# Loading x in slices and modulating the next pass's x ahead of the down projection, in a four-pass decoder layer

## The chip, the cores and the metric

One Trainium2 chip, all eight cores. Each core runs the same program on its own share of the batch: one prompt of 2048 positions and 16 sample sequences of 8 positions each. The metric is device microseconds of the slowest core.

## The reference

One layer of a hybrid decoder trunk, for a prompt group and a sample group that share the weights. D_MODEL is 1024, D_FF is 2816, there are 8 heads of 128.

```python
mod = silu(c) @ w_ada + b_ada                    # per sequence, not per position
sh1, sc1, g1, sh2, sc2, g2 = split(mod)
u = x * (1 + sc1) + sh1
z = u @ w_in                                     # pool | q | f | i | out gate | gate A | gate B
y_pool = pool_mixer(z_pool)                      # trailing-window means, per-group map
y_hgrn = hgrn2_mixer(z_q, z_f, z_i, z_og)        # gated recurrence per head, chunkwise
merged = sigmoid(z_ga) * (y_pool @ w_a) + sigmoid(z_gb) * (y_hgrn @ w_b)
x = layer_norm(ALPHA * x + g1 * (merged @ w_out))
h = x * (1 + sc2) + sh2
x = layer_norm(ALPHA * x + g2 * ((silu(h @ w_gate) * (h @ w_up)) @ w_down))
```

So x is used twice: for u, at the head of the layer, and in the residual sum behind the output projection.

## The kernel before

**Layout.** Activations are kept transposed: 128 partitions by 8 blocks of 128 channels, positions along the free axis. The positions are worked through in four passes (`for ps_ in range(NPASS)`, line 479) of 512 prompt positions; the last pass also carries the 128 sample positions (columns 512 to 639 of each tile). All weights are loaded again in every pass.

**A pass, in program order.** (1) The load of x into XT (lines 498 to 500): one transfer of 2 MB, in the last pass a second one of 512 KB for the sample positions. (2) u into UT, block by block on VectorE (lines 501 to 505). (3) Four pairs of heads (lines 657 to 664), each a projection and a chunkwise recurrence; in pass 0 the rest of the modulation vectors follows (line 671). (4) The pooling mixer (676 to 712). (5) The merge of both mixers (715 to 733). (6) The output projection with the residual sum into X1 (735 to 745), which reads XT a second time. (7) A layer normalization in place and the modulated input HT of the feed-forward part (746 to 755); HT is the same memory as UT. (8) Gate and up products, 22 blocks, into AT (758 to 769). (9) The down projection, 8 blocks of 22 matmuls each, summed into X1 (770 to 782). (10) The second layer normalization (783 to 786) and the store of y from X1 (787 to 788).

**Order and waits.** Each engine runs its instructions in program order. The helper class Trk (lines 47 to 176) records for every operation the tiles it reads and writes, as tokens, and emits semaphore waits ahead of the instruction. All DMAs are issued by SyncE in program order (line 98), and a DMA that must wait holds up all DMAs behind it. A DMA that writes a token waits for the last write of that token and for all its readers, so two loads on one token run one behind the other. `fence` (line 337) is a one-element write on VectorE that counts as a write of all the tokens it is given, and so waits for their readers.

**Weights.** A unit is 1 MB (2048 columns of 128 partitions, in float32; 704 KB for the down projection, 512 KB for w_a). A unit is loaded into one of two staging buffers, and ScalarE casts it to bf16 into one of six buffers:

```python
 391        def _load(ap, nel):
 394            s_, st = STG[i % 2], tSTG[i % 2]
 395            b, bt = WBF[i % 6], tWBF[i % 6]
 396            K.dma(s_[:, :nel], ap, st, True)
 397            ACT(b[:, :nel], s_[:, :nel], AF.Copy, r=[st], w=[bt])
```

`next_unit` (line 403) hands out the units in the order of a list and stays two units ahead in program order. The list of a pass is put up only at the head of that pass (`sched(seq)`, line 495), so no unit of a pass is issued before the store of the y of the pass before. In the down projection each block takes two units (lines 771 and 772), and the first two units of that stage have been asked for while the last gate and up units are handed out.

The places where x is read:

```python
 502                TS(UT[:, k, 0:512], XT[:, k, 0:512], mcol(8 + k), mcol(k), ALU.mult, ALU.add, r=[tXT, tMODT], w=[tUT])
 742                            STT(X1[:, j, 0:512], pm[:, :512], mcol(16 + j), XT[:, j, 0:512], ALU.mult, ALU.add, r=[tpm, tMODT, tXT], w=[tX1])
```

For the sample positions two VectorE products and sums by block stand beside each (lines 504, 505, 744, 745), with a row of TM as scratch.

Of the kernel before, what the change touches and what calls it, by code (L numbers as in the profile page):

```python
# [6 lines left out]
F32 = mybir.dt.float32  # L7
BF16 = mybir.dt.bfloat16
AF = mybir.ActivationFunctionType
ALU = mybir.AluOpType  # L10
# [5 lines left out]
TL = 640  # L16
NPASS = 4
# [161 lines left out]
def build_nc():  # L179
# [3 lines left out]
    d_xT = din("xT", [128, 8, 2176])  # L183
# [22 lines left out]
    with es:  # L206
        K = Trk(nc)
        T = K.tok
# [5 lines left out]
        def carve_at(off, nel, dt):  # L214
            nb = nel * (2 if dt == BF16 else 4)
            assert off % 4 == 0
            a = arena[:, off // 4:(off + nb + 3) // 4]
            if dt == BF16:
                a = a.bitcast(BF16)[:, :nel]
            return a  # L220

        def carve(nel, dt):
            off = apos[0]
            nb = (nel * (2 if dt == BF16 else 4) + 63) // 64 * 64
            apos[0] += nb
            assert apos[0] <= ARENA_F * 4, "arena overflow"
            return carve_at(off, nel, dt)

        v3 = lambda a, n0: a.rearrange("p (a b) -> p a b", a=n0)
        UT = v3(carve(8 * TL, BF16), 8); tUT = T("UT")  # L230
        HT = UT; tHT = T("HT")
        X1 = v3(carve(8 * TL, F32), 8); tX1 = T("X1")
        XT = v3(carve(8 * TL, F32), 8); tXT = T("XT")
        at_off = apos[0]
        AT = v3(carve(22 * TL, BF16), 22); tAT = T("AT")
        apos[0] = at_off
# [56 lines left out]
        TM = [carve(512, F32) for _ in range(2)]; tTM = [T("TM%d" % i) for i in range(2)]  # L293
# [43 lines left out]
        def fence(toks):  # L337
            K.op("dve", lambda e: e.memset(DUMMY[:, 0:1], 0.0), (), list(toks) + [tDUM])

        def TS(out, in0, s1, s2, op0, op1=None, r=(), w=(), eng="dve"):  # L340
            if op1 is None:
                K.op(eng, lambda e: e.tensor_scalar(out=out, in0=in0, scalar1=s1, scalar2=None, op0=op0), r, w)  # L342
            else:
                K.op(eng, lambda e: e.tensor_scalar(out=out, in0=in0, scalar1=s1, scalar2=s2, op0=op0, op1=op1), r, w)  # L344

        def TT(out, in0, in1, op, r=(), w=(), eng="dve"):
            K.op(eng, lambda e: e.tensor_tensor(out=out, in0=in0, in1=in1, op=op), r, w)  # L347

        def STT(out, in0, sc, in1, op0, op1, r=(), w=()):
            K.op("dve", lambda e: e.scalar_tensor_tensor(out=out, in0=in0, scalar=sc, in1=in1, op0=op0, op1=op1), r, w)  # L350
# [101 lines left out]
        def mcol(pk):  # L452
            return MODT[:, pk, 0:1]

        def mrow(pk):
            return MODT[:, pk, 1:17].unsqueeze(2).to_broadcast([128, 16, 8])

        s3 = lambda a: a.rearrange("p (a b) -> p a b", a=16)
# [17 lines left out]

        mctr = [0]

        for ps_ in range(NPASS):
            last = ps_ == NPASS - 1  # L480
            base = ps_ * 512
            tgs = [(0, 512, False)] + ([(512, 128, True)] if last else [])
            seq = []
            for h in range(8):
                seq += [(d_win[2 + 2 * h], 2048), (d_win[3 + 2 * h], 2048)]
            if ps_ == 0:
                seq += [(d_wada[u], 2048) for u in range(8, 24)]
            seq += [(d_win[0], 2048), (d_win[1], 2048)]
            for u in range(4):
# [4 lines left out]
            seq += [(d_wd[u], 1408) for u in range(16)]  # L494
            sched(seq)

            fence([tUT, tHT])
            K.dma(XT[:, :, 0:512], d_xT[:, :, base:base + 512], tXT, True)
            if last:
                K.dma(XT[:, :, 512:640], d_xT[:, :, 2048:2176], tXT, True)  # L500
            for k in range(8):
                TS(UT[:, k, 0:512], XT[:, k, 0:512], mcol(8 + k), mcol(k), ALU.mult, ALU.add, r=[tXT, tMODT], w=[tUT])
                if last:
                    TT(s3(TM[0][:, 0:128]), s3(XT[:, k, 512:640]), mrow(8 + k), ALU.mult, r=[tXT, tMODT], w=[tTM[0]])
                    TT(s3(UT[:, k, 512:640]), s3(TM[0][:, 0:128]), mrow(k), ALU.add, r=[tTM[0], tMODT], w=[tUT])
            fence(ln_toks + hg_toks + [tAT, tYHG, tMRG, tYPOOL])
            pnb[0] = 4

# [167 lines left out]
            for g in range(4):  # L676
                if g % 2 == 0:
                    pw_, tpw = next_unit(); pw = v3(pw_, 8)
                w = 2 << g
# [35 lines left out]
            for u in range(4):  # L715
# [4 lines left out]
                for jj in range(2):  # L720
                    j = 2 * u + jj
# [13 lines left out]
            for u in range(4):  # L735
                wo_, two = next_unit(); wo = v3(wo_, 8)
                for jj in range(2):
                    j = 2 * u + jj
                    for (c0, n, is_s) in tgs:
                        pm, tpm = proj(wo, two, 8, jj * 128, MRG, tMRG, c0, n)  # L740
                        if not is_s:
                            STT(X1[:, j, 0:512], pm[:, :512], mcol(16 + j), XT[:, j, 0:512], ALU.mult, ALU.add, r=[tpm, tMODT, tXT], w=[tX1])
                        else:
                            TT(s3(TM[0][:, 0:128]), s3(pm[:, 0:128]), mrow(16 + j), ALU.mult, r=[tpm, tMODT], w=[tTM[0]])
                            TT(X1[:, j, 512:640], TM[0][:, 0:128], XT[:, j, 512:640], ALU.add, r=[tTM[0], tXT], w=[tX1])
            fence([tUT, tHT])
            for (c0, n, is_s) in tgs:
                layer_norm_inplace(c0, n)
# [9 lines left out]
            for u in range(11):  # L758
                wg_, twg = next_unit(); wg = v3(wg_, 8)
                wu_, twu = next_unit(); wu = v3(wu_, 8)  # L760
                for jj in range(2):
                    fc = 2 * u + jj
                    for (c0, n, is_s) in tgs:
                        pg, tpg = proj(wg, twg, 8, jj * 128, HT, tHT, c0, n)
                        pu, tpu = proj(wu, twu, 8, jj * 128, HT, tHT, c0, n)
                        mctr[0] += 1
                        i2 = mctr[0] % 4
                        ACT(TA[i2][:, :n], pg[:, :n], AF.Silu, r=[tpg], w=[tTA[i2]])
                        TT(AT[:, fc, c0:c0 + n], TA[i2][:, :n], pu[:, :n], ALU.mult, r=[tTA[i2], tpu], w=[tAT])
            for j in range(8):  # L770
                wda_, twda = next_unit(); wda = v3(wda_[:, :1408], 11)
                wdb_, twdb = next_unit(); wdb = v3(wdb_[:, :1408], 11)
                for (c0, n, is_s) in tgs:
                    pd, tpd = pbank()
                    for kc in range(22):
                        wv, wt = (wda, twda) if kc < 11 else (wdb, twdb)
                        MM(pd[:, :n], wv[:, kc % 11, :], AT[:, kc, c0:c0 + n], kc == 0, kc == 21, r=[wt, tAT], w=[tpd])
                    if not is_s:
                        STT(X1[:, j, 0:512], pd[:, :512], mcol(40 + j), X1[:, j, 0:512], ALU.mult, ALU.add, r=[tpd, tMODT, tX1], w=[tX1])
                    else:  # L780
                        TT(s3(TM[0][:, 0:128]), s3(pd[:, 0:128]), mrow(40 + j), ALU.mult, r=[tpd, tMODT], w=[tTM[0]])
                        TT(X1[:, j, 512:640], TM[0][:, 0:128], X1[:, j, 512:640], ALU.add, r=[tTM[0], tX1], w=[tX1])
# [118 lines left out]
```

How the kernel before makes its waits and increments, by code:

```python
        def run(e, name):  # L138
            seen = {}
            for o in ops[name]:
                for d in o.deps:
                    if d[0] == "e":
                        sem, val, key = esem[d[1].eng], d[1].val, d[1].eng
                    else:
                        sem, val, key = d[1].dsem, d[2], id(d[1])
                    if seen.get(key, 0) >= val:
                        continue
                    e.wait_ge(sem, val)
                    seen[key] = val
                if o.fn is None:
                    continue
                ins = o.fn(e)
                if o.dtok is not None:
                    ins.then_inc(o.dtok.dsem, 16)
                elif o.inc:
                    ins.then_inc(esem[name], 1)
```

## Time and profile before

| | us |
|---|---|
| median of three runs | 2909.83 |
| the three runs | 2928.37, 2853.04, 2909.83 |
| the profiled execution, its own time | 2854.14 |
| its span, slowest core (core 7) | 2852.3 |
| spans of the eight cores | 2808.9 to 2852.3 |
| busy: TensorE, ScalarE, VectorE | 1420.3, 1055.8, 974.1 |
| mean granted TensorE clock, core 7 | 0.717 |

The profile and all rows below are of core 7. Times count from the start of its span. PE is TensorE, ACT ScalarE, DVE VectorE, SP (SPq for its queue) SyncE; the operations stand under the line of the helper that records them (L359 a matmul, L354 and L356 an activation, L344 and L342 a tensor-scalar operation, L347 a tensor-tensor operation, L350 a scalar-tensor-tensor operation, L338 a fence, L101 a DMA issue), and all tiles in SBUF have the one name arena. A DMA is named by the tensor in device memory: xT is x, yT is y, win, wg, wu, wd, wo, wa the weights. The granted clock is a share of 2.4 GHz; 0.5 is the lower of its two levels.

### The profile page before, as it was taken

The numbers are of one execution on the slowest core, as the hardware profiler recorded it, in microseconds if no ns is written. First come the engines' busy times: TensorE is split into PE (matmuls) and PEld (weight loads), VectorE is DVE, ScalarE is ACT, GpSimd is POOL, SyncE is SP. The second block draws the span as 40 slices with busy tenths as digits, with TensorE's granted clock in tenths as the row PEclk, the third lists the DMA queues.
The fourth block names the chain that finished last, engine by engine and source line by source line (L and its number), as shares of the span: only waits on it lengthen the run. The fifth ranks groups of instructions, "written<-read, shape, count | busy, mean of one in ns | idle before, by whom it ended". The sixth has DMA issues, their size and how long they took to land.

```text
span 2852.3 us, 27987 instructions; the slowest of 8 cores (2808.9 to 2852.3 us)
## 1 busy us (share of the span) xinstructions
PE 1420.3 (50%) x8148; PEld 690.3 (24%) x8148; DVE 974.1 (34%) x2293; ACT 1055.8 (37%) x1270; POOL 228.5 (8%) x212
## 2 busy tenths in 40 slices
PE   2434266691444574943353739813424422463893
PEld 1222122340222222411221213302212210132451
DVE  1444212314344314133434141145454362115325
ACT  3434433552443244523442435512323211233452
POOL 0111000000111010000111100001121120010000
PEclk9666577896666687975665869955656655687897
DMA  7211644573311252734220526551211312441461
GB/s 244 89 60 61 242 139 148 175 247 122 120 60 52 81 193 104 263 105 162 89 82 30 174 99 235 193 169 30 89 50 69 118 30 52 88 163 62 175 224 64
DMA packets 97476, 353.13 MB, mean 124 GB/s; under 512 B 23216, under 2 KB 42928, under 8 KB 65584
## 3 DMA queue, kind: packets, MB, share of 16 engines
q1 hardware_dynamic: 97328, 351.36, 36.8%
q8 instruction: 68, 1.11, 0.2%
q14 instruction: 80, 0.66, 0.1%
HBM read 332.99 MB, written 18.35 MB: 123 GB/s over the span
## 4 chain that ended last, share of the span: by engine, by line
DMA 25%; PE 23%; DVE 17%; ACT 14%; issue 14%; POOL 5%; SPq 1%; DVEq 1%; ACTq 0%; POOLq 0%
PE PS L359 22%; ACT arena L354 12%; DMA arena<-win 9%; DVE arena L347 7%; DMA arena<-wu 6%; POOL arena L347 5%; DVE arena L350 4%; DMA arena<-wd 4%; DVE arena L365 3%; DMA arena<-wada 2%; ACT arena L356 2%; DVE arena L344 2%; DMA arena<-spT 1%; SPq L101 1%; DMA arena<-wo 1%
## 5 line engine op out<-in xcount | busy, mean ns | idle before, releaser
L359 PE MATMUL PS<-arena 128*128 128x512 bf16 (+5 forms) x8012 | 1407.0, 337 | 1416.4 <-POOL arena L347 368.2
L359 PEld LDWEIGHTS PS<-arena 128*128 128x128 bf16 (+1 forms) x8012 | 676.1, 107 | 2146.0 <-issue 1742.6
L354 ACT ACTIVATE arena<-arena 128x128 bf16<-128x128 f32 (+5 forms) x647 | 732.3, 1151 | 852.1 <-DMA arena<-win 355.9
L354 ACT ACTIVATE arena<-PS 128x512 f32<-128x512 f32 (+4 forms) x490 | 245.4, 528 | 746.2 <-PE PS L359 440.6
L347 POOL TENSOR_TENSOR arena<-arena 128x512 bf16<-128x512 f32 (+4 forms) x208 | 228.3, 1111 | 2342.3 <-DVE arena L347 1414.1
L347 DVE TENSOR_TENSOR arena<-arena 128x4 f32<-128x4 f32 (+11 forms) x525 | 261.5, 501 | 69.9 <-ACT arena L354 34.7
L350 DVE SCALAR_TENSOR_TENSOR arena<-arena,PS 128x128 f32<-128x128 f32 (+1 forms) x336 | 127.9, 406 | 396.8 <-ACT arena L354 304.6
L347 DVE TENSOR_TENSOR arena<-arena,PS 128x512 bf16<-128x512 f32 (+3 forms) x182 | 113.2, 622 | 403.0 <-PE PS L359 212.1
L365 DVE TENSOR_TENSOR_SCAN arena<-arena 128x64 f32<-128x64 f32 (+1 forms) x384 | 92.2, 264 | 300.1 <-ACT arena L356 273.7
L356 ACT ACTIVATE arena<-arena 128x512 f32<-128x512 f32 (+2 forms) x112 | 85.6, 764 | 113.3 <-DVE arena L344 107.1
L350 DVE SCALAR_TENSOR_TENSOR arena<-PS,arena 128x512 f32<-128x512 f32 x74 | 54.2, 732 | 203.7 <-PE PS L359 203.7
L385 DVE RECIPROCAL arena<-arena 128x512 f32<-128x512 f32 (+1 forms) x40 | 112.3, 2840 | 0.4
L344 DVE TENSOR_SCALAR arena<-arena 128x512 f32<-128x512 f32 (+7 forms) x165 | 69.0, 418 | 107.6 <-DMA arena<-xT 61.5
L350 DVE SCALAR_TENSOR_TENSOR arena<-arena 128x4 f32<-128x4 f32 (+4 forms) x210 | 79.2, 379 | 22.5 <-DVE arena L347 3.3
L347 DVE TENSOR_TENSOR arena<-PS,arena 128x512 bf16<-128x512 f32 (+2 forms) x56 | 29.1, 519 | 76.4 <-PE PS L359 75.0
L342 DVE TENSOR_SCALAR arena<-PS 128x4 f32<-128x4 f32 (+3 forms) x50 | 12.5, 251 | 121.9 <-PE PS L359 121.9
L354 ACT ACTIVATE arena<-PS,arena 128x512 bf16<-128x512 f32 (+1 forms) x20 | 12.5, 623 | 60.6 <-PE PS L359 60.2
L368 DVE COPY arena<-arena 128x16 f32<-128x16 f32 x32 | 5.6, 174 | 83.4 <-ACT arena L354 82.1
L342 DVE TENSOR_SCALAR arena<-PS,arena 128x17 f32<-128x17 f32 x48 | 11.3, 235 | 62.0 <-PE PS L359 58.2
L342 DVE TENSOR_SCALAR arena<-arena 128x4 f32<-128x4 f32 (+7 forms) x115 | 24.4, 225 | 7.3
L362 PE MATMUL PS<-arena 128*128 128x128 bf16 x136 | 22.5, 310 | 0.0
L362 PEld LDWEIGHTS PS<-arena 128*128 128x128 bf16 x136 | 15.8, 146 | 0.1
(8 smaller groups left out, 12.9 us busy)
## 6 DMA issues: line engine op xcount, KB each, us to landing
arena<-win SPq DMA_DIRECT2D x104, 1024.0 KB, 6.0
arena<-wg SPq DMA_DIRECT2D x44, 1024.0 KB, 5.7
arena<-wu SPq DMA_DIRECT2D x44, 1024.0 KB, 6.1
arena<-wd SPq DMA_DIRECT2D x64, 704.0 KB, 4.6
arena<-wada SPq DMA_DIRECT2D x24, 1024.0 KB, 6.3
arena<-wb SPq DMA_DIRECT2D x16, 1024.0 KB, 6.4
arena<-wo SPq DMA_DIRECT2D x16, 1024.0 KB, 5.6
arena<-xT SPq DMA_DIRECT2D x4, 2048.0 KB, 15.8
```

The costliest lines, as they stand in the source:

```text
L101: o = Op(q, lambda e: e.dma_start(out=out, in_=in_))
L342: K.op(eng, lambda e: e.tensor_scalar(out=out, in0=in0, scalar1=s1, scalar2=None, op0=op0), r, w)
L344: K.op(eng, lambda e: e.tensor_scalar(out=out, in0=in0, scalar1=s1, scalar2=s2, op0=op0, op1=op1), r, w)
L347: K.op(eng, lambda e: e.tensor_tensor(out=out, in0=in0, in1=in1, op=op), r, w)
L350: K.op("dve", lambda e: e.scalar_tensor_tensor(out=out, in0=in0, scalar=sc, in1=in1, op0=op0, op1=op1), r, w)
L354: K.op("act", lambda e: e.activation(out=out, in_=in_, func=func, scale=scale), r, w)
L356: K.op("act", lambda e: e.activation(out=out, in_=in_, func=func, scale=scale, bias=bias), r, w)
L359: K.op("pe", lambda e: e.matmul(out, lhsT=lhsT, rhs=rhs, start=start, stop=stop), r, w)
L362: K.op("pe", lambda e: e.transpose(out=out, in_=in_, identity=IDB), r, w)
L365: K.op("dve", lambda e: e.tensor_tensor_scan(out=out, data0=d0, data1=d1, initial=1.0, op0=ALU.mult, op1=ALU.add), r, w)
L368: K.op(eng, lambda e: e.tensor_copy(out=out, in_=in_), r, w)
L385: K.op("dve", lambda e: e.reciprocal(out=out, in_=in_), r, w)
```

## The change

XT, 20 KB per partition, is taken out and three rotating slices XS of one block (640 positions) come in. A slice is loaded by a function of its own, `load_x_chunk`: one DMA of 256 KB, and for the last pass a second one of 64 KB on the same token. u is computed by another, `phase1`, which loads block by block and modulates. It is called for pass 0 at the head of the loop, and for each further pass between the gate and up products and the down projection of the pass before. The residual sum behind the output projection loads its block of x again. The list of weights moves into a function, `sched_pass`, called where the list was put up before; the list is the same.

```diff
-        XT = v3(carve(8 * TL, F32), 8); tXT = T("XT")
+        XS = [carve(TL, F32) for _ in range(3)]; tXS = [T("XS%d" % i) for i in range(3)]
...
+        def load_x_chunk(k, q):
+            i = xctr[0] % 3
+            xctr[0] += 1
+            K.dma(XS[i][:, 0:512], d_xT[:, k, q * 512:(q + 1) * 512], tXS[i], True)
+            if q == NPASS - 1:
+                K.dma(XS[i][:, 512:640], d_xT[:, k, 2048:2176], tXS[i], True)
+            return XS[i], tXS[i]
+
+        def phase1(q):
+            fence([tUT, tHT])
+            for k in range(8):
+                xs_k, txs = load_x_chunk(k, q)
+                TS(UT[:, k, 0:512], xs_k[:, 0:512], mcol(8 + k), mcol(k), ALU.mult, ALU.add, r=[txs, tMODT], w=[tUT])
+                if q == NPASS - 1:
+                    TT(s3(TM[0][:, 0:128]), s3(xs_k[:, 512:640]), mrow(8 + k), ALU.mult, r=[txs, tMODT], w=[tTM[0]])
+                    TT(s3(UT[:, k, 512:640]), s3(TM[0][:, 0:128]), mrow(k), ALU.add, r=[tTM[0], tMODT], w=[tUT])
...
-            fence([tUT, tHT])
-            K.dma(XT[:, :, 0:512], d_xT[:, :, base:base + 512], tXT, True)
-            if last:
-                K.dma(XT[:, :, 512:640], d_xT[:, :, 2048:2176], tXT, True)
-            for k in range(8):
-                TS(UT[:, k, 0:512], XT[:, k, 0:512], mcol(8 + k), mcol(k), ALU.mult, ALU.add, r=[tXT, tMODT], w=[tUT])
...
+            sched_pass(ps_)
+
+            if ps_ == 0:
+                phase1(0)
             fence(ln_toks + hg_toks + [tAT, tYHG, tMRG, tYPOOL])
...
                         if not is_s:
-                            STT(X1[:, j, 0:512], pm[:, :512], mcol(16 + j), XT[:, j, 0:512], ALU.mult, ALU.add, r=[tpm, tMODT, tXT], w=[tX1])
+                            xs_j, txs_j = load_x_chunk(j, ps_)
+                            STT(X1[:, j, 0:512], pm[:, :512], mcol(16 + j), xs_j[:, 0:512], ALU.mult, ALU.add, r=[tpm, tMODT, txs_j], w=[tX1])
                         else:
                             TT(s3(TM[0][:, 0:128]), s3(pm[:, 0:128]), mrow(16 + j), ALU.mult, r=[tpm, tMODT], w=[tTM[0]])
-                            TT(X1[:, j, 512:640], TM[0][:, 0:128], XT[:, j, 512:640], ALU.add, r=[tTM[0], tXT], w=[tX1])
+                            TT(X1[:, j, 512:640], TM[0][:, 0:128], xs_j[:, 512:640], ALU.add, r=[tTM[0], txs_j], w=[tX1])
...
+            if not last:
+                phase1(ps_ + 1)
             for j in range(8):
                 wda_, twda = next_unit(); wda = v3(wda_[:, :1408], 11)
```

## Rows read from the trace of the kernel before

**Rows 1.** The page, chain that ended last: shares of the span by engine.

```profile
DMA 25%; PE 23%; DVE 17%; ACT 14%; issue 14%; POOL 5%; SPq 1%; DVEq 1%; ACTq 0%; POOLq 0%
```

**Rows 2.** Stage table: stretch, length, busy by engine, granted clock, DMA share, GB/s.

```profile
604.00:649.00 45.00, 40.75 (x176) 17.12 (x176) 5.61 (x9) 18.91 (x14) 0.00 (x0) 0.96 0.65 205
649.00:706.00 57.00, 5.38 (x17) 1.84 (x18) 27.81 (x37) 9.14 (x4) 0.00 (x0) 0.60 0.34 111
```

**Rows 3.** List of waits, whole span: total us, times, longest us.

```profile
ACT arena L354 <- DMA arena<-wd: 95.1, 58, 3.4
...
DVE arena L344 <- DMA arena<-xT: 61.5, 4, 21.0
```

**Rows 4.** Pieces of the chain, down projection of pass 0: start, duration, what.

```profile
601.94 4.10 DMA arena<-wd
...
644.48 1.39 ACT arena L354
...
646.00 2.55 PE PS L359 x11
```

**Rows 5.** Timeline between passes 0 and 1: start, duration, instruction, idle before and releaser.

```profile
683.03 0.61 SPq L101 DMA_DIRECT2D yT<-arena  x1
...
700.67 5.13 DVE L344 TENSOR_SCALAR arena<-arena 128x512 bf16<-128x512 f32 x8 [17.71 <-DMA arena<-xT]
703.48 1.91 ACT L354 ACTIVATE arena<-arena 128x2048 bf16<-128x2048 f32 x1 [46.80 <-DMA arena<-win]
...
705.95 3.57 PE L359 MATMUL PS<-arena 128*128 128x512 bf16 x8 [47.23 <-DVE arena L338]
```

**Rows 6.** DMA issues from 680 to 730: count, KB each, us to landing.

```profile
arena<-win SPq DMA_DIRECT2D x8, 1024.0 KB, 6.0
yT<-arena SPq DMA_DIRECT2D x1, 2048.0 KB, 9.2
arena<-xT SPq DMA_DIRECT2D x1, 2048.0 KB, 16.8
```

**Rows 7.** Timeline between passes 2 and 3, SyncE's queue and ScalarE.

```profile
1880.57 15.58 SPq L101 DMA_DIRECT2D arena<-xT  x2
...
1903.37 1.91 ACT L354 ACTIVATE arena<-arena 128x2048 bf16<-128x2048 f32 x1 [49.93 <-DMA arena<-win]
```

**Rows 8.** Timeline around the start of the down projection, passes 0 and 2.

```profile
598.32 0.33 SPq L101 DMA_DIRECT2D arena<-wd  x1
...
602.59 1.48 DVE L347 TENSOR_TENSOR arena<-arena,PS 128x512 bf16<-128x512 f32 x2 [4.85 <-ACT arena L354]
...
1793.57 0.33 SPq L101 DMA_DIRECT2D arena<-wd  x1
1796.15 0.33 SPq L101 DMA_DIRECT2D arena<-wd  x1
```

**Rows 9.** DMA issues of the whole span: count, KB each, median us to landing.

```profile
arena<-wa SPq DMA_DIRECT2D x16, 512.0 KB, 3.6
...
nhp<-arena SPq DMA_DIRECT2D x8, 64.0 KB, 1.7
...
arena<-wpg SPq DMA_DIRECT2D x1, 256.0 KB, 4.5
```

**Rows 10.** Timeline of the output projection, pass 0 and pass 3.

```profile
462.54 0.33 SPq L101 DMA_DIRECT2D arena<-wg  x1
...
463.32 16.64 PE L359 MATMUL PS<-arena 128*128 128x512 bf16 x64 [3.45 <-POOL arena L347]
...
2575.20 0.75 DVE L350 SCALAR_TENSOR_TENSOR arena<-PS,arena 128x512 f32<-128x512 f32 x1 [4.57 <-PE PS L359]
...
2591.46 0.29 DVE L347 TENSOR_TENSOR arena<-arena 128x128 f32<-128x128 f32 x1
```

**Rows 11.** Timeline of the start: modulation vectors ready, first cast of pass 0.

```profile
43.11 0.23 DVE L342 TENSOR_SCALAR arena<-arena 128x136 f32<-128x136 f32 x1
...
51.18 1.91 ACT L354 ACTIVATE arena<-arena 128x2048 bf16<-128x2048 f32 x1 [9.55 <-DMA arena<-win]
```

More of the change, by code:

```diff
@@ L477, in build_nc, with sched_pass @@
         mctr = [0]
[L479 to L482, printed above, removed]
+        xctr = [0]
+        def load_x_chunk(k, q):
[13 more added lines that the diff above has]
+                    TT(s3(UT[:, k, 512:640]), s3(TM[0][:, 0:128]), mrow(k), ALU.add, r=[tTM[0], tMODT], w=[tUT])
+        def sched_pass(q_):
             seq = []
@@ L485, in build_nc @@
                 seq += [(d_win[2 + 2 * h], 2048), (d_win[3 + 2 * h], 2048)]
-            if ps_ == 0:
+            if q_ == 0:
                 seq += [(d_wada[u], 2048) for u in range(8, 24)]
@@ L495, in build_nc @@
             sched(seq)
-            fence([tUT, tHT])
-            K.dma(XT[:, :, 0:512], d_xT[:, :, base:base + 512], tXT, True)
-            if last:
-                K.dma(XT[:, :, 512:640], d_xT[:, :, 2048:2176], tXT, True)
-            for k in range(8):
-                TS(UT[:, k, 0:512], XT[:, k, 0:512], mcol(8 + k), mcol(k), ALU.mult, ALU.add, r=[tXT, tMODT], w=[tUT])
-                if last:
-                    TT(s3(TM[0][:, 0:128]), s3(XT[:, k, 512:640]), mrow(8 + k), ALU.mult, r=[tXT, tMODT], w=[tTM[0]])
-                    TT(s3(UT[:, k, 512:640]), s3(TM[0][:, 0:128]), mrow(k), ALU.add, r=[tTM[0], tMODT], w=[tUT])
+        for ps_ in range(NPASS):
+            last = ps_ == NPASS - 1
+            base = ps_ * 512
+            tgs = [(0, 512, False)] + ([(512, 128, True)] if last else [])
+            sched_pass(ps_)
+            if ps_ == 0:
+                phase1(0)
             fence(ln_toks + hg_toks + [tAT, tYHG, tMRG, tYPOOL])
```

## The prediction

> **What bounds the kernel now.** First the chain that ended last, by engine [rows 1]: no engine holds more than a quarter of the span, so shares of busy time say little and each stage must be read by itself. Then the table by stage [rows 2]: the stage of the down projection of pass 0 (604 to 649 us) has TensorE at its high clock level (0.96 granted) and the DMA engines at 0.65, while the stretch from its end to the first matmul of pass 1 (649 to 706 us) has 5.4 us of TensorE work in 57 us. These are the two stages that the change touches. The list of waits [rows 3] says what they wait for: ScalarE, which casts each weight unit, waited 58 times and 95.1 us in all for units of the down projection, and VectorE waited 61.5 us, four times, for x. The pieces of the chain [rows 4] show the order in the down projection: load, cast, load, cast. Unit 3 is issued at 601.94, the last cast (unit 15) ends at 645.87, the last eleven matmuls run 646.00 to 648.55. That is 43.9 us for 14 units, 3.14 us each, against 2.55 us that TensorE needs for one. So this stage runs at the pace of load and cast through two staging buffers; a load that is issued late makes the stage end late.
>
> The pass boundary is read from the timeline [rows 5] and the landing times [rows 6]. The store of y is issued at 683.03 and lands 9.2 us later, at 692.2; the load of x is issued at 683.74, lands after 16.8 us at 700.5, that is 8.3 us behind the store. The first weight unit is cast at 703.48, 2.9 us behind x; VectorE modulates x from 700.67 to 705.8, and the first matmul starts at 705.95, at the end of both. So both ways out of the boundary, weights and u, queue behind the 2 MB of x.
>
> **The change, part by part.** The sum is made against the profiled execution's 2854.1 us (its span is 2852.3); the three runs shown lie at 2853 to 2928 with a median of 2910, so it stands 2% below the median and at the fast end.
>
> *1. Boundaries (gain).* The x load leaves the queue between the store of y and the first weights. By the order of landing above, the first unit then lands 2.9 us behind the store, at 695.1 instead of 703.4: 8.3 us. The modulation, 8 instructions in 5.13 us [rows 5], leaves the path as well, since u is ready; what is late next is the cast of unit 0, then the loads of units 2 to 5, which each wait for a cast and move up with it. Two boundaries: -16.6. Before pass 3 the gain is larger: there two x loads share one token, the second waits on SyncE for the first, and no weight is issued until both are out, 15.58 us from 1880.57; the first cast is at 1903.37 [rows 7]. With store and weight alone the unit would land at 1879.9 + 9.2 + 2.9 = 1892.0, a gain of 11.3. Together -28. Bounds: -15 (the store's writes and the weights get in each other's way) to -40 (12 to 14 each, if the store too gets faster beside fewer reads).
>
> *2. Down projection of passes 0 and 1 (loss).* The eight slices stand in SyncE's queue between units 1 and 2 of the down projection. Slices 0 to 2 have free buffers. Slice 3 waits for the modulation of slice 0, which waits for the fence, that is for the last product of the gate stage: it ends at 602.59 + 1.48 = 604.1 [rows 8]. Behind the waiting slice stand units 2 and 3, which were issued at 598.32 and 601.94 [rows 4, 8]. Modulation steps take 0.64 us each (5.13 / 8). So slice 3 goes out at 604.9; with a landing time L it is modulated at 604.9 + L + 0.6, slice 6 follows, slice 7 0.4 us later, unit 2 at 609.4 and unit 3 at 609.8 for L = 3.0: 11 and 8 us late. Both then travel together behind two slices (about 1 us) and their casts queue. Since the stage is paced by this chain, the delay of about 10.5 us reaches its end: +21 for two passes. TensorE itself has units 0 and 1 (5 us of work) to start with and then waits.
>
> L is not in the trace. The only load of that size took 4.5 us, at the start behind other loads; 64 KB took 1.7 and 512 KB 3.6 us [rows 9], which by size gives 2.5. SyncE's queue is nearly empty here, so I lean to the second: L = 3.0, ends 1.7 and 4.5. (At these ends the two passes lose 16 or 28 us.) The Trainium skill, DMA: Bandwidth & Descriptors, section Anatomy of one DMA, gives for another issuing path about 2.0 us fixed plus the bytes at 436 GB/s, by which a slice is an estimated 2.6 us; the whole sum below would then be some 8 us smaller. No run here shows it yet, and both rows of other sizes lie close to it.
>
> *3. Down projection of pass 2 (loss).* Here each slice of pass 3 is two loads on one token. As at the third boundary [rows 7], the second waits on SyncE until the first has landed. Eight slices thus go through one by one, with the rest of the queue behind. Slice 0 is issued after unit 1 (1793.57 [rows 8]), lands behind it at about 1799; seven more at L + 0.45 = 3.45 make 24; unit 2 goes out at 1823 instead of 1796.15 [rows 8]. Units 2 and 3 are 27 and 24 us late, the stage's end about 25. Ends by L: +16 and +41. VectorE's two small products per slice hide in this.
>
> *4. Second use of x, after the output projection.* Slices are loaded again beside the weights of that stage. In passes 0 to 2 the 64 matmuls take 16.64 us, 2.1 per block; block j + 3 comes 6 us after block j has freed its buffer, more than L. The first gate unit, now issued at 462.54 [rows 10], waits for block 0's sum instead (about 468), but is needed only after the normalization. Slices 4 and 6 stand behind a 1 MB gate or up unit and come just in time or about 1 us late: +0.5 a pass, +1.5, ends 0 and +9. The cover is the time from buffer to block; without it each late slice costs up to L.
> In pass 3 each slice again blocks SyncE until its first part is there. Slice 3 can go when block 0 is through (2575.20 plus 1.35 for the sum and its sample part [rows 10], 2576.5). Five slices at 3.45, two of them with a 1 MB unit of 6.0 us [rows 6] in front (+3 each), and 1.7 for the last small part: 2601.5, and the last sums end at 2602.8 where they now end at 2591.46 + 0.29 [rows 10]: +11. Ends +3 and +19.
>
> *5. Start.* The first weights of pass 0 now stand behind slice 7, and slice 3 behind the modulation of slice 0, which waits for the modulation vectors, ready at 43.3 [rows 11]. Slice 3 goes out at 44.1, slice 6 after it has landed and been modulated at 47.8, slice 7 and the first weight by 48.7; with the 6.0 us that a unit takes [rows 6] it lands at 54.7, and its cast starts some 3 us after the present 51.18 [rows 11]: +3, ends 0 and +6.
>
> *What costs nothing.* The eight modulation steps in the down projection run while VectorE is idle there (it works 5.6 of 45 us, [rows 2]). The extra traffic (2176 x 1024 x 4 bytes read a second time, 8.9 MB) counts only where it stands in front of a weight, above.
>
> Sum: -28 + 21 + 25 + 1.5 + 11 + 3 = +33.5. So 2854.1 + 33.5 = 2888 us, 1.2% slower, which lies inside the 2% (57 us) that a measurement of this kernel can tell from no change.
>
> **The rivals.**
> *A. The late weights are caught up.* If the down projection has slack that the chain hides (loads run ahead once SyncE is free), terms 2 and 3 shrink to the bytes that they add, about 2 MB each at the stage's 205 GB/s [rows 2], half of it unseen: 5 a pass instead of 10.5, 10.5 and 25. Sum -28 + 15 + 1.5 + 11 + 3 = +2, or 2856, and with the best ends of the other terms -40 + 15 + 0 + 3 + 0 = -22, or 2832: not slower. For it: 45 us of stage at 0.65 of the DMA engines. Against: 14 units at a steady 3.14 us, with ScalarE waiting 58 times.
> *B. SyncE's serial slices cost more.* With L = 4.5, as the one load of this size took [rows 9], term 2 is 28, term 3 is 41, term 4 is 28, the start 6 and the boundaries give 23: +80, 2934 us, slower by 2.8%. It decides from L = 4.0 on. For it: all eight cores load at once here. Against: rows of 512 KB at 3.6.
> *C. TensorE's clock falls.* When it stands idle in the down projection and then works in short bursts, it may stay at the low level (1.2 of 2.4 GHz). The matmuls at the start of pass 1 take 3.57 / 8 = 446 ns [rows 5] against 2.55 / 11 = 232 ns [rows 4]; one unit would take 4.9 us, more than the 3.14 of its load, or 25 us a stage: +75 on top, 2963 us. The Trainium skill, TensorE: Matmul & The Clock Gate, section HAM oscillation, says that waits for loads between short bursts throw the clock back each time. Against: in the present stage bursts of 2.55 us with gaps stand at 0.96 [rows 2].
> *D. The hoist does not do what it says:* if something else (the store of y, the casts) sets the first matmul, the boundaries give 15 or less and all losses stand: +46, 2900 us. For it: the weights too stand behind the store of y, before and after. Against: x and the first weight land one behind the other [rows 5, 6].
>
> **How the numbers follow.** Forecast 0.57, A 0.19, B 0.12, C 0.04, D 0.08. The forecast's own range, by L from 2.4 to 3.8, is about 2870 to 2910. The range reaches down to half of A and up beyond B: 2845 to 2950. Slower by over 2%: B and C, 0.16; faster by over 2% needs 57 us where only 28 to 40 can be won: 0.03; within 2%: 0.81.
>
> **What would show it.** Right: TensorE idle for 39 us before the first matmul of pass 1 instead of 47 [rows 5]; the third boundary about 11 shorter; in the down projection a hole of 5 us after the first 22 matmuls in passes 0 and 1 and of some 18 in pass 2, the stage 55 us long and 70; SyncE waiting for the first part of a slice in both stages of doubled slices; the last pass's output projection 30 us instead of 20. Wrong: unit 2 of the down projection issued near its old place, a stage of 45 us in spite of a late unit 2, or granted clock under 0.8 there.

## The result and the profile after

| | us |
|---|---|
| before, median of 10 runs | 2856.95 (2845.81 to 2928.37) |
| changed kernel, median of 10 runs | 2928.37 (2902.49 to 2977.24) |
| ratio of the times, with its 95% interval | 1.0166 [1.0131, 1.0202] |
| the profiled execution, its own time | 2908.01 |
| its span, slowest core (core 5) | 2906.3 |
| spans of the eight cores | 2881.0 to 2906.3 |

The ratio leaves out, on both sides, executions in which one die ran at a lower clock, so it is not the quotient of the two medians. It is +47 us on 2854 (37 to 58). The forecast was +33.5. The change costs time, the interval is clear of zero, and its upper end just crosses 2%. All rows of after below are of core 5, and those of an experiment are of that run's slowest core.

The chain by engine says as little as before [rows 1]: DMA 26%, PE 22%, no other over 17%.

The stage table, down projection of pass 0 and the stretch up to the first matmul of pass 1 (columns as in [rows 2]):

```profile
611.00:671.00 60.00, 44.73 (x176) 17.57 (x174) 10.15 (x16) 19.41 (x15) 0.00 (x0) 0.89 0.59 191
671.00:719.00 48.00, 6.33 (x17) 2.06 (x18) 22.97 (x27) 8.89 (x3) 0.00 (x0) 0.55 0.27 85
```

The first stretch has the 176 matmuls of [rows 2] in 60 us instead of 45; the second is 48 us instead of 57. The two stages that the change touches moved against each other, and the loss is the larger part.

The list of waits answers [rows 3]:

```profile
ACT arena L354 <- DMA arena<-wd: 151.7, 58, 26.7
...
DVE arena L350 <- DMA arena<-xT: 36.0, 15, 6.1
...
DVE arena L344 <- DMA arena<-xT: 27.5, 18, 3.4
```

VectorE's wait for x ahead of the modulation fell from 61.5 to 27.5 us. But ScalarE now waits 151.7 us for units of the down projection instead of 95.1, as many times, and one of these waits lasts 26.7 us where the longest was 3.4. The second line is new: the residual sum (L350) waits for its slice. Where the long waits come from is seen in the same list for SyncE's own queue:

```profile
SPq L148 <- DVE arena L344: 75.6, 17, 45.7
SPq L148 <- DMA arena<-xT: 74.9, 29, 5.9
...
SPq L148 <- DVE arena L350: 50.1, 14, 12.8
```

L350 is the residual sum, which reads a slice: its 50.1 us are waits for a slice buffer. L344 is the modulation, but also the last step of a normalization: 60.0 of the 75.6 us are the two stores of y at the end, which waited 61.3 us in the kernel before, and only 15.6 us, in 15 waits, are for a slice buffer. In the middle line 16 of the 29 waits, 52 us of the 74.9, are in the two stages of doubled slices, where the second load on one token waits for the first; the others are loads into a buffer whose slice is still landing. All DMAs behind such a wait stand too.

The timeline from the gate stage of pass 0 to the first matmul of pass 1 answers [rows 5] and [rows 8]:

```profile
602.90 13.07 SPq L101 DMA_DIRECT2D arena<-xT  x8
...
610.88 6.60 PE L359 MATMUL PS<-arena 128*128 128x512 bf16 x22 [2.94 <-DVE arena L338]
...
614.31 0.55 DVE L344 TENSOR_SCALAR arena<-arena 128x512 bf16<-128x512 f32 x1 [1.59 <-DMA arena<-xT]
...
616.45 44.07 SPq L101 DMA_DIRECT2D arena<-wd  x14
...
623.14 1.38 ACT L354 ACTIVATE arena<-arena 128x1408 bf16<-128x1408 f32 x1 [13.65 <-DMA arena<-wd]
...
624.66 11.57 PE L359 MATMUL PS<-arena 128*128 128x512 bf16 x44 [7.19 <-ACT arena L354]
...
704.63 0.65 SPq L101 DMA_DIRECT2D yT<-arena  x1
...
716.55 1.91 ACT L354 ACTIVATE arena<-arena 128x2048 bf16<-128x2048 f32 x1 [38.57 <-DMA arena<-win]
...
718.71 3.57 PE L359 MATMUL PS<-arena 128*128 128x512 bf16 x8 [38.05 <-ACT arena L354]
```

Read it by what was queued. The eight slices hold SyncE from 602.90 to 615.97; unit 2 goes out only at 616.45, ScalarE idles 13.65 us before it casts that unit, and TensorE 7.19 us. At the pass boundary the first cast now comes 11.9 us behind the store (704.63 to 716.55) instead of 20.5, and TensorE is idle for 38.05 us instead of 47.23.

Pieces of the chain in pass 0 (answers [rows 4]):

```profile
611.48 2.66 DMA arena<-xT
...
616.94 7.85 DMA arena<-wd
...
624.87 1.39 ACT arena L354
```

Unit 3 is issued at 616.94 and lands 7.85 us later, against 4.10 in [rows 4], with unit 2 issued half a microsecond before it and two slices just ahead of both. On the mean of the eight cores and of passes 0 and 1 it is 6.8 us against 4.6.

Pieces of the chain in pass 2, where each slice has two loads on one token: the first and the last of six such steps, 3.24 us apart ((1845.70 - 1829.51) / 5), and then a weight unit.

```profile
1829.51 2.71 DMA arena<-xT
...
1845.70 2.70 DMA arena<-xT
...
1849.42 6.34 DMA arena<-wd
```

The landing times from 440 to 485 us (output projection of pass 0), then from 600 to 620 (they answer [rows 6] and [rows 9]):

```profile
arena<-xT SPq DMA_DIRECT2D x8, 256.0 KB, 6.1
...
arena<-xT SPq DMA_DIRECT2D x8, 256.0 KB, 3.0
```

So the median slice takes 3.0 us where SyncE's queue is nearly empty and 6.1 where 1 MB units travel beside it; slices 6 and 7 of that output projection take 8.2 and 7.4. The Trainium skill, DMA: Bandwidth & Descriptors, section Anatomy of one DMA, gives for another issuing path what comes to an estimated 2.6 us for a slice; the 2.7 to 3.0 on a nearly empty queue agree with it, the 6.1 do not.

The output projection, VectorE's timeline of pass 0 and pass 3 (answers [rows 10]); in each pass the sum that waits longest for its slice:

```profile
481.50 0.75 DVE L350 SCALAR_TENSOR_TENSOR arena<-PS,arena 128x512 f32<-128x512 f32 x1 [4.71 <-DMA arena<-xT]
...
2641.94 0.75 DVE L350 SCALAR_TENSOR_TENSOR arena<-PS,arena 128x512 f32<-128x512 f32 x1 [6.13 <-DMA arena<-xT]
```

The third boundary and the start, SyncE and ScalarE (answer [rows 7] and [rows 11]):

```profile
46.52 20.05 SPq L101 DMA_DIRECT2D arena<-win  x6
...
52.86 1.91 ACT L354 ACTIVATE arena<-arena 128x2048 bf16<-128x2048 f32 x1 [13.49 <-DMA arena<-win]
...
1934.16 0.55 SPq L101 DMA_DIRECT2D yT<-arena  x1
...
1946.53 1.91 ACT L354 ACTIVATE arena<-arena 128x2048 bf16<-128x2048 f32 x1 [38.99 <-DMA arena<-win]
```

At the start the first cast comes at 52.86 instead of 51.18; on the mean of the cores it is 56.1 instead of 50.0. At the third boundary it comes 12.37 us behind the store. In the kernel before, the store stands here, and its first cast at 1903.37 [rows 7], 23.46 us behind it:

```profile
1879.91 0.56 SPq L101 DMA_DIRECT2D yT<-arena  x1
```

**The terms, measured.** One core's stages scatter by some microseconds, so the same marks (the store of y, the first matmul, the first and last sum of the output projection, the last product of the gate stage, the last sum of the down projection) were read from the timelines of all eight cores in both profiled executions. Differences in us:

| term of the forecast | forecast | core 7 | mean of 8 cores |
|---|---|---|---|
| 1 boundaries, store to first sum of the output projection | -28 | -30.5 | -20.5 |
| 2 down projection, passes 0 and 1 | +21 | +26.6 | +26.0 |
| 3 down projection, pass 2 | +25 | +28.7 | +25.2 |
| 4 output projection, passes 0 to 2 | +1.5 | +7.2 | +8.0 |
| 4 output projection, pass 3 | +11 | +11.0 | +12.5 |
| 5 start, to the first sum | +3 | -0.7 | +5.2 |
| everything between | 0 | -0.8 | +2.2 |
| sum | +33.5 | +41.5 | +58.6 |

The slowest core of each execution gives +54 (2906.3 - 2852.3), the timed runs +47. At the first matmul the boundaries had given 30.1 on the mean (6.5, 7.1 and 16.5); 9.6 of it was gone by the first sum.

### The profile page after: what moved, and what is told of

It is laid out like the page before. It is cut to its first block, busy times and chain, and to the rows that moved or that the text cites. A ratio compares the mean times of both kernels' runs of the same rounds, so it can differ in the third digit from the quotient of the medians.

```text
span 2906.3 us, 28255 instructions; the slowest of 8 cores (2881.0 to 2906.3 us)
## 1 busy us (share of the span) xinstructions
PE 1445.8 (50%) x8148; PEld 695.8 (24%) x8148; DVE 972.4 (33%) x2293; ACT 1055.9 (36%) x1270; POOL 228.5 (8%) x212
## 4 chain that ended last, share of the span: by engine, by line
DMA 26%; PE 22%; DVE 17%; issue 14%; ACT 13%; POOL 5%; DVEq 1%; SPq 1%; ACTq 0%; POOLq 0%
PE PS L359 22%; ACT arena L354 11%; DMA arena<-win 8%; DVE arena L347 7%; DMA arena<-wu 6%; POOL arena L347 5%; DVE arena L350 4%; DMA arena<-wd 4%; DMA arena<-xT 3%; DVE arena L365 3%; DMA arena<-wada 2%; ACT arena L356 2%; DVE arena L344 2%; DMA arena<-spT 1%; DVEq L148 1%
## 5 line engine op out<-in xcount | busy, mean ns | idle before, releaser
L359 PE MATMUL PS<-arena 128*128 128x512 bf16 (+5 forms) x8012 | 1432.4, 340 | 1444.6 <-ACT arena L354 519.9
L350 DVE SCALAR_TENSOR_TENSOR arena<-arena,PS 128x128 f32<-128x128 f32 (+1 forms) x336 | 127.8, 406 | 396.9 <-ACT arena L354 301.2
L350 DVE SCALAR_TENSOR_TENSOR arena<-PS,arena 128x512 f32<-128x512 f32 x74 | 54.2, 732 | 241.0 <-PE PS L359 205.1
L344 DVE TENSOR_SCALAR arena<-arena 128x512 f32<-128x512 f32 (+7 forms) x165 | 69.0, 418 | 72.8 <-ACT arena L356 29.7
L350 DVE SCALAR_TENSOR_TENSOR arena<-arena 128x4 f32<-128x4 f32 (+4 forms) x210 | 79.2, 379 | 22.7 <-DVE arena L347 3.6
L342 DVE TENSOR_SCALAR arena<-PS 128x4 f32<-128x4 f32 (+3 forms) x50 | 12.5, 250 | 121.3 <-PE PS L359 121.3
L354 ACT ACTIVATE arena<-PS,arena 128x512 bf16<-128x512 f32 (+1 forms) x20 | 12.5, 624 | 60.8 <-PE PS L359 60.4
L362 PEld LDWEIGHTS PS<-arena 128*128 128x128 bf16 x136 | 15.8, 145 | 0.2 <-issue 0.2
(8 smaller groups left out, 12.9 us busy)
```

The source lines that it names most:

```text
L354: K.op("act", lambda e: e.activation(out=out, in_=in_, func=func, scale=scale), r, w)
L359: K.op("pe", lambda e: e.matmul(out, lhsT=lhsT, rhs=rhs, start=start, stop=stop), r, w)
L362: K.op("pe", lambda e: e.transpose(out=out, in_=in_, identity=IDB), r, w)
```

## The experiments

Ratios are times divided by those of the kernel before, with 95% intervals. Stage lengths are means over the eight cores, read as above: an output projection from its first to its last sum, a down projection from the gate stage's last product to its own last sum, the start from zero to the first matmul of pass 0.

**e1_sep_token: the changed kernel, with a token of its own for the sample part of a slice.**

```diff
-                K.dma(XS[i][:, 512:640], d_xT[:, k, 2048:2176], tXS[i], True)
+                K.dma(XS[i][:, 512:640], d_xT[:, k, 2048:2176], tXQ[i], True)
```

and the sample readers of a slice wait for tXQ[i].

> The changed kernel, with a token of its own for the sample part of each slice, so that SyncE no longer waits between the two loads of a slice; same bytes, same places. If the wait on SyncE is the cost: the down projection of pass 2 (mean over the cores, from the last gate product to the last sum) falls from 70.6 us to 58, as in passes 0 and 1, and the output projection of pass 3 (first to last sum) from 27.8 to 18 to 20; together 20 to 22 us less than the change, ratio to before about 1.009. If the bytes or the small transfers are the cost: both stay within 3 us, ratio 1.016.

Measured: 1.0088 [1.0048, 1.0128]. The down projection of pass 2 falls from 70.6 to 58.9 us, the output projection of pass 3 from 27.8 to 16.3; the other stages stay. SyncE's queue ahead of pass 3's modulation:

```profile
1808.27 15.92 SPq L101 DMA_DIRECT2D arena<-xT  x16
1824.34 34.25 SPq L101 DMA_DIRECT2D arena<-wd  x11
```

Sixteen loads in 15.92 us; in the changed kernel they take 28.65, from 1820.14 to 1848.79. So the shared token costs 11.7 + 11.5 = 23 us, 0.8% of the time, half of the loss, and is nearly the whole difference between a pass of term 2 and term 3.

**e2_eight_slots: e1 with eight slice buffers instead of three.**

```diff
-XS = [carve(TL, F32) for _ in range(3)]
+XS = [carve(TL, F32) for _ in range(8)]
-            i = xctr[0] % 3
+            i = xctr[0] % 8
```

> As e1, and with eight slices in place of three, so that no slice waits for a buffer: same bytes, same small transfers, same places, no wait in SyncE's queue beyond the first use. If the waits are the cost: the down projections of passes 0 to 2 go from 57 to 71 us to 47 to 50 (the 2 MB still stand in front of unit 2), the output projections come back to 12 to 13 us in passes 0 to 2 and 15 to 17 in pass 3, and the boundaries keep their gain: ratio 0.995 to 1.003. If the bytes are the cost: 1.01 or more. If the clock is the cost: granted clock in the down projection below 0.9 with matmuls at the low level throughout the stage.

Measured: 0.9992 [0.9972, 1.0012]: no loss and no gain against the kernel before. The output projections of passes 0 to 2 are back at 12.5 to 13.0 us (before: 12.4 to 12.7), that of pass 3 is at 15.8 (15.2), the start at 53.3 (52.3); the down projections are 51.4, 52.3 and 54.3 us, where 47 to 50 had been expected. SyncE's queue in pass 0:

```profile
597.28 4.09 SPq L101 DMA_DIRECT2D arena<-xT  x8
601.51 48.01 SPq L101 DMA_DIRECT2D arena<-wd  x14
```

Eight slices go out in 4.09 us with no wait, and unit 2 leaves at 601.51, ahead of the gate stage's last product as in the kernel before [rows 8]. Yet ScalarE casts it only 11.4 us later:

```profile
612.88 1.38 ACT L354 ACTIVATE arena<-arena 128x1408 bf16<-128x1408 f32 x1 [9.09 <-DMA arena<-wd]
```

On the mean of the cores and of passes 0 and 1, unit 2 is issued 2.2 us later than before against that product and lands 9.5 us behind its issue instead of 5.1. So waiting for a buffer is worth another 1%, and a part remains that is hardly a wait of SyncE: 2 MB of slices in one burst ahead of unit 2, 7 to 9 us a pass.

**e8_spread: e1, but slice j of the next pass is loaded and modulated behind block j of the down projection.**

```diff
-            if not last:
-                phase1(ps_ + 1)
             for j in range(8):
...
+                if not last:
+                    phase1(ps_ + 1, [j])
```

> As e1, three slices, but each slice of the next pass is loaded and modulated behind one block of the down projection, so that two weight units stand in SyncE's queue between two slices and no slice waits long for a buffer. If the wait is the cost: down projections of passes 0 to 2 at 45 to 50 us instead of 57 to 59, the boundaries as in the change, the output projections as in e1 (2 to 3 us more than before): ratio 0.993 to 1.000. If the place beside the down projection costs by its bytes: 53 us and more, ratio above 1.003.

Measured: 0.9968 [0.9943, 0.9992]. The down projections are 47.9, 46.6 and 47.6 us, within 2 to 3 us of before. SyncE's queue alternates between one slice and two units:

```profile
604.18 0.33 SPq L101 DMA_DIRECT2D arena<-xT  x1
606.99 3.81 SPq L101 DMA_DIRECT2D arena<-wd  x2
610.95 0.33 SPq L101 DMA_DIRECT2D arena<-xT  x1
```

The same 2 MB, with three buffers, cost a third of what they cost as a burst over eight. So most of the cost is the place in the queue; what is left, 2 to 3 us a pass, is not separated further.

**e7_one_slot: e1 with one slice buffer.** The suspected cost is made larger: every slice waits for the reader of the one before.

```diff
-XS = [carve(TL, F32) for _ in range(3)]
+XS = [carve(TL, F32) for _ in range(1)]
-            i = xctr[0] % 3
+            i = xctr[0] % 1
```

> As e1 (a token of its own for the sample part), but one slice buffer in place of three: each slice waits on SyncE for the modulation or the sum of the slice before it, so the suspected wait is about doubled, with the same bytes in the same places. If the wait is the cost: the down projections of passes 0 to 2 go from 57 to 59 us to 70 to 80 (seven times a landing of 2.7 to 3.0 and a modulation step of 0.6 behind the last gate product), the output projections of passes 0 to 2 from 15 to 28 to 36 us, that of pass 3 from 16 to 30 or more, the start 10 us longer: ratio 1.04 to 1.06. If bytes or small transfers are the cost: as e1, 1.009.

Measured: 1.0474 [1.0418, 1.0531]. Down projections 72.4, 72.1 and 74.0 us, output projections 29.0, 28.9, 29.2 and 31.7, start 72.6 (before: 52.3).

```profile
632.48 30.84 SPq L101 DMA_DIRECT2D arena<-xT  x8
663.48 41.51 SPq L101 DMA_DIRECT2D arena<-wd  x14
```

Eight slices one by one hold SyncE for 30.84 us, and the stage is 28 us longer than before. The delay of unit 2 reaches the stage's end nearly in full; next to nothing is caught up.

**e3_no_hoist: the changed kernel with the modulation back at the head of each pass.**

```diff
-            if ps_ == 0:
-                phase1(0)
+            phase1(ps_)
...
-            if not last:
-                phase1(ps_ + 1)
```

> The slices without the hoist: each pass loads and modulates its own x at its head, as before, in three rotating slices. If SyncE's order is the cost: the down projections come back to 44 to 46 us, the output projections keep their loss (2 to 3 us in passes 0 to 2, 12 in pass 3), and the boundaries get longer instead of shorter: from the store of y to the first matmul some 24 us before passes 1 and 2 (21 before the change, 14 after it) and 40 or more before pass 3, where the doubled slices go one by one (30 and 14). Sum +45 to +55 us, ratio 1.016 to 1.02. If the hoist's place beside the down projection were the cost in itself: 1.00 to 1.005.

Measured: 1.0165 [1.0126, 1.0205], the same as the whole change. The down projections are back at 44.3, 43.9 and 44.3 us (before: 44.6, 44.5, 45.4), and the boundaries, store to first matmul, are 25.8, 25.6 and 40.9 instead of 20.9, 21.1 and 30.4. The third one in SyncE's queue:

```profile
1895.95 0.55 SPq L101 DMA_DIRECT2D yT<-arena  x1
1896.60 32.24 SPq L101 DMA_DIRECT2D arena<-xT  x16
1928.99 18.77 SPq L101 DMA_DIRECT2D arena<-win  x6
```

The queue of slices is paid wherever it stands: in front of the down projection's units or in front of the next pass's. With these slices the hoist is worth nothing.

**e4_whole_tile: the hoist without the slices.** The kernel before with its tile XT and one load of 2 MB, issued for the next pass behind the output projection's last sum (XT's last reader); the modulation stands ahead of the down projection, and there is no second load of x. The sample part has its own token.

```diff
+            if not last:
+                load_x(ps_ + 1)
...
+            if not last:
+                phase1(ps_ + 1)
```

> The hoist without the slices: x stays one tile and one load (the sample part on a token of its own), issued behind the output projection of the pass before, where the DMA engines stand idle during the normalization, and modulated ahead of the down projection as in the change. No second load of x. If the gain at the boundaries is real and only the slices cost: down projection 45 us, output projections as before, boundaries as in the change (14 us to the first matmul), 20 to 28 us less than before, ratio 0.990 to 0.993. If the boundary's gain is given back later in the pass (weights late all the same): 0.998 to 1.0.

Measured: 0.9923 [0.9886, 0.996], 22 us faster than before. The down projections are 44.6, 47.3 and 44.4 us (before: 44.6, 44.5, 45.4) and the output projections as before; the boundaries fall to 14.8, 14.9 and 14.7, and at the first sum of the output projection they have given 6.2, 4.0 and 10.6, or 20.8, about what the changed kernel had (20.5). The load has the whole gate stage to land; it goes out at 472.48, and the gate and up units behind it at 473.55 and 474.06. In SyncE's queue:

```profile
472.48 0.60 SPq L101 DMA_DIRECT2D arena<-xT  x1
...
678.41 0.63 SPq L101 DMA_DIRECT2D yT<-arena  x1
```

This settles what the hoist itself gives: about 20 us (11 to 33 by the interval). What the slices cost in the changed kernel is the rest, 47 + 22, some 70 us.

In e4 the first activation on a product of pass 1 comes 35.1 us behind the store (678.41 to 713.48):

```profile
690.33 1.91 ACT L354 ACTIVATE arena<-arena 128x2048 bf16<-128x2048 f32 x1 [38.85 <-DMA arena<-win]
...
713.48 2.04 ACT L354 ACTIVATE arena<-PS 128x512 f32<-128x512 f32 x4
```

The first cast comes 11.9 us behind the store, and 23 us go by before the six units of the first pair of heads are cast. What bounds the boundary now is those units, which stand behind the store of y and cannot be asked for before it. The next two kernels take that away.

**e5_early_list: e4, with the next pass's weight list put up ahead of the down projection.**

```diff
+                sched_pass(ps_ + 1)
```

> As e4, and the list of the next pass's weights is put up ahead of the down projection, so that the first two units are loaded and cast before the normalization and only units 2 to 5 stand behind the store of y. If the queue behind the store sets the head of a pass: the first matmul follows at once on the fence, the six casts of the head end some 7 us earlier than in e4, ratio 0.983 to 0.988. If the first matmul alone counted (it moves by 14 us a boundary): 0.977. If the casts of six units at their own pace set it: 0.992 as e4.

Measured: only two executions can be compared, 2820.69 and 2806.53 us, against some 2855 to 2873 before, so there is no interval. SyncE's queue and ScalarE between passes 0 and 1:

```profile
643.23 3.71 SPq L101 DMA_DIRECT2D arena<-win  x2
687.42 0.63 SPq L101 DMA_DIRECT2D yT<-arena  x1
688.21 26.81 SPq L101 DMA_DIRECT2D arena<-win  x6
...
714.51 2.04 ACT L354 ACTIVATE arena<-PS 128x512 f32<-128x512 f32 x4
```

Two units now come before the store; the next ones still stand behind it, because the store waits in SyncE's queue for the normalization. The first activation is 27.1 us behind the store instead of 35.1. Half of that is given back: the casts of the two early units stand on ScalarE ahead of the normalization, and the store comes 37 to 38 us behind the down projection's last sum instead of 34.

**e6_store_behind: e5, with the store of y issued behind the next pass's first six units.** y stays in X1 until the units of the first two heads have been handed out (get_units of h0 and h1); X1 is next written in the output projection.

```diff
-                K.dma(o_yT[:, :, dcol:dcol + n], X1[:, :, c0:c0 + n], tX1, False)
+                if last:
+                    K.dma(o_yT[:, :, dcol:dcol + n], X1[:, :, c0:c0 + n], tX1, False)
+                else:
+                    ypend.append(base)
```

> As e5, and the store of y is issued behind the first six weight units of the next pass, so that all six are loaded and cast during the normalization, when the DMA engines and ScalarE have little to do. If SyncE's order at the boundary is what is left of it: the first gates of the recurrence follow the end of the normalization at once instead of some 33 us behind the store, 25 to 30 us less per boundary than e4, ratio 0.960 to 0.972. If the transfers of the weights disturb the normalization or the head of the pass waits for something else: 0.980 or more.

Measured: 0.9578 [0.9526, 0.963], profiled at 2741.86 us, a little better than expected and faster than both kernels. The same view:

```profile
641.01 23.06 SPq L101 DMA_DIRECT2D arena<-win  x6
686.28 0.63 SPq L101 DMA_DIRECT2D yT<-arena  x1
...
686.31 2.07 ACT L354 ACTIVATE arena<-PS 128x512 f32<-128x512 f32 x4 [11.99 <-DVE arena L338]
```

Six units are loaded while the normalization runs, and the first activation of pass 1 stands beside the store instead of 27 us behind it. Three boundaries at 27 us are 81 us; the spans of the two profiled executions differ by 79 (2818.9 to 2739.9), the two compared executions of each kernel by 71 on the mean (2813.6 to 2743.0).

## Why the prediction was right and wrong

**The mechanism was right.** Slices that wait for buffers hold SyncE's queue, the down projection's units go out late, and the stage ends later by that delay. Step by step: unit 2 was to go out 5.3 us behind the gate stage's last product (604.1 to 609.4) and went out 5.7 behind it (from 609.25 + 1.48 = 610.73 to 616.45). In pass 2 the eight slices were to take some 29 us of SyncE's queue (1793.57 to 1823) and took 28.65; term 3 was +25 and measured +25.2. The holes of TensorE were put at 5 us in passes 0 and 1 and at 18 in pass 2 and are 7.19, 6.11 and 20.22; the idle time of TensorE at the first boundary was put at 39 and is 38.05; the third boundary was to be 11 shorter and its first cast is 11.1 earlier.

**What failed was sizes, all to one side, and the reading of the sum as no difference.** These steps of the forecast were too kind:

- *"the delay of about 10.5 us reaches its end"* (term 2). It does, but it is 13.0 a pass. The step followed unit 3: 8 us late at its issue, and some 2.5 more for two units and two slices travelling together. On the mean of the cores and of passes 0 and 1 that is nearly right: its issue is 9.0 late and its cast ends 11.2 late. But unit 2, issued 12.0 late (forecast 11), has its cast end 12.4 late, and unit 4 needs the staging buffer of unit 2: its cast ends 12.1 late and that of the last unit 12.9. The stage's end follows unit 2, not unit 3.
- *"Slices 4 and 6 ... come just in time or about 1 us late: +0.5 a pass"* (term 4). It is 2.7 a pass. L = 3.0 was taken for a nearly empty queue and used in a stage where 1 MB units are in flight, where L is 6.1 and 8.2 for slice 6; the sum of block 6 then waits 4.71 us. With 8.0 the measured value lies in the range that was given, 0 to 9. The forecast had priced the units in front of a slice in pass 3, at 3 us each, and there the term held (+11, measured 12.5).
- *"the loads of units 2 to 5, which each wait for a cast and move up with it"* (term 1). At the first matmul the gain is there, 30.1 on the mean, but at the first sum it is -20.5, and e4 gives -20.8 without any slice. That core 7, from whose rows the term was read, shows -30.5 is luck: from store to first sum its three stretches took 1453.8 us together, the longest of the eight (mean 1442.9), and in the changed kernel it stands at the mean (1423.3 and 1422.4); in e8 it shows -21.4. At the third boundary the first matmul moved up by 16.5 us but the first sum by only 9.7: before, that matmul stood behind VectorE's modulation while the six units went on loading.
- *"its cast starts some 3 us after the present 51.18"* (term 5). The first cast of pass 0 comes 6.1 us later on the mean, the first sum 5.2.
- *"the 2% (57 us) that a measurement of this kernel can tell from no change"* (the last step of the sum). The interval of this measurement is 0.35% to either side. By it +1.2% can be told from none: the forecast's own sum was a loss and was put as no difference, and the loss measured is +1.66%.

**The sum.** The forecast was read from one core, and that core lost 41.5 us. On the mean of cores the boundaries give 7.5 us less, the down projection takes 5.2 more, the second use of x 8.0 more, the start 2.2 and everything between 2.2; that is the 25 us from +33.5 to +58.6. The +47 us of the timed runs lies between the core and the mean. The 2908 us of the profiled execution lies inside the range given and at the upper end of the likeliest one's own, 2870 to 2910.

**Two slips in the working** change neither the sum nor the order of the chances. The 43.9 us from the issue of unit 3 to the last cast are 13 units (3 to 15) at 3.38 us, not 14 at 3.14. And the upper end of term 3 is 25 + 7 x 1.5 = 35.5 by its own step, not 41, so that rival B would be +75, about 2929 us.

**The rivals.** *A, the late weights are caught up,* falls: in e7 slices hold the queue for 30.84 us, and the stage is 28 us longer. *B, L = 4.5 in the serial slices,* falls by the pieces of the chain: 2.7 us each, 3.24 a step. It names the right quantity in the wrong place: L was large beside the 1 MB units. *C, TensorE's clock,* falls as a price, though the clock does fall: the stage shows 0.89 instead of 0.96. The table by stretch and the bursts show where:

```profile
624.60:628.40 3.80, 3.74 (x10) 1.34 (x11) 0.00 (x0) 1.38 (x1) 0.00 (x0) 0.52 0.67 199
...
637.19 2.53 PE L359 MATMUL PS<-arena 128*128 128x512 bf16 x11 [0.95 <-ACT arena L354]
640.12 2.53 PE L359 MATMUL PS<-arena 128*128 128x512 bf16 x11 [0.40 <-ACT arena L354]
...
651.30 11.48 PE L359 MATMUL PS<-arena 128*128 128x512 bf16 x44 [2.64 <-ACT arena L354]
```

Behind 7.19 us of idleness the granted clock is 0.52, near its lower level (1.2 GHz), and ten matmuls take 3.74 us; from 628.40 to 649.00 it is 1.00, the higher level, and the bursts of 11 behind gaps of 0.40 and 0.95 us take 230 ns a matmul. Behind 2.64 us of idleness it is 0.60 again (651.30 to 655.50). The Trainium skill, TensorE: Matmul & The Clock Gate, section HAM oscillation, tells of waits for loads between short bursts that throw the clock back each time; the waits there are longer than most gaps here, and the trace agrees behind the long gaps alone. Even so both runs of 44 matmuls end in a wait for the next cast (0.95 us at 637.19, 1.53 at 664.32), so that the lower level costs this stage nothing. *D, the hoist does not do what it says,* came to nearly the right time (2900) by a rule that does not hold: weights and first matmul do come earlier, by 30 us at the first matmul. A third of that is absent at the first sum, which is a weaker form of it.

**Left open.** What sets the 2.2 us between the marked stages, and why the start lost 5.2 us on the mean but nothing on core 7, whose first cast is 6.6 us late like the others, was not tried. That e5 alone is faster than e4 rests on two executions.

## What to carry to other kernels

On a queue that issues in program order, a load that must wait for a buffer holds up everything urgent queued behind it; so look at what stands behind, and put such a load where its buffer is already free or behind the loads that are due sooner (e1 took half of the loss away, e2 and e8 all of it, without touching the arithmetic, and e4 loads the whole tile at a place where nothing waits). A hoist of work pays only if what it queues for is free there: here the same hoist gave 20 us or nothing. And ask what the boundary waits for next: moving a store, which nobody waits for, behind the next loads gave 70 to 80 us, more than three times what the hoist gave, and it was found only in the profile of the kernel in which the first wait was gone.

## What was not expected of the hardware

The same 256 KB load takes 2.7 us to land on a nearly empty queue and 6.1 (median) behind 1 MB units. In e2, where all slices go out at once, unit 2 is issued in time and yet cast 11.4 us after its issue: bytes ahead in the queue cost like a wait.

The 44 matmuls from 624.66, behind 7.19 us of idleness, took 263 ns each on the mean, those from 651.30, behind 2.64 us, 261, and the 22 that open the stage at 610.88, behind 2.94 us, 300, against the 230 ns of the bursts. Each time the granted clock was near its lower level at first (0.56, 0.52 and 0.60), and these are the low stretches behind the stage's 0.89.
